# FFN gate and up products by one level of a seven-product Strassen form, and the next supertile's norm applied in the last output quarter

## The diff under test

For all pairs of gate and up chunks but the first three of each supertile, the 2x2 block product (rows gate and up, K in two halves of 8 blocks, columns the two token halves) is computed by the Winograd form of Strassen's method: seven products of 8 matmuls in place of eight, with four sums of weight blocks per pair (`hsum`), four sums of activation blocks per supertile (`h2sums`), and partial results added in PSUM or by DVE. Normalized activations move from `mg` to `B11`, `T3`, `B21`, `B22`. The pairs' weights have two sets of two slots, in the place of the ring's slots, and three sums beside each. The next supertile's squares are still summed between the pairs, but its norm is applied between the chunks of the last output quarter. The last output quarter of the second supertile has two weights loaded early where it had eleven. Modulation products (`ada_some`) move from FFN quarter 0 to the mixer B heads and the output projection.

```diff
+        def hsum(out, in0, in1, op, key=0.0):
+            g.op('dve', lambda e: e.tensor_tensor(out=out.ap, in0=in0.ap, in1=in1.ap, op=op),
+                 reads=[in0, in1], writes=[out], cost=0.155 + in0.ncols * 0.00053, key=key)
...
-        def phaseA_next(s, step):
-            tok0 = s * ST
-            if step < 16:
-                k = step
-                if k == 0:
-                    phaseA_next.q = ring(HT + 8 * KB, 3, 1024, F32)
-                    phaseA_next.x = ring(HT + 20 * KB, 2, 1024, F32)
-                    phaseA_next.xi = 0
-                x = phaseA_next.x()
-                dma('sp', x, xT[k, :, tok0:tok0 + ST], psem[k % 2], writes=[x], nbytes=1 << 19)
-                acc = sb(HT + 28 * KB, 1024, F32)
-                q = phaseA_next.q() if k else acc
+        accN = sb(104 * KB, 1024, F32)
+        rsN = sb(40 * KB, 1024, F32)
+        n_s = ring(100 * KB, 2, 512, F32)
+        n_x = ring(76 * KB, 3, 1024, F32)
+        npos = [0]
+
+        def stats_next(s, k):
+            for hf in range(2):
+                x = n_s()
+                c0 = s * ST + hf * 512
+                dma('sp', x, xT[k, :, c0:c0 + 512], psem[npos[0] % 2], writes=[x], nbytes=1 << 18)
+                npos[0] += 1
+                q = x if k else H(accN, hf)
                 act(q, x, AF.Square, key=8)
                 if k:
-                    tt(acc, acc, q, ALU.add, key=8)
-                return
-            k = step - 16
-            rs = sb(202 * KB, 1024, F32)
+                    tt(H(accN, hf), H(accN, hf), q, ALU.add, key=8)
+
+        def apply_next(s, k):
             if k == 0:
                 for hf in range(2):
-                    norm_finish(sb(HT + 28 * KB, 1024, F32), rs, hf)
-            xs = [sb(HT + 24 * KB, 1024, F32), sb(HT + 28 * KB, 1024, F32)]
-            for hf in range(2):
-                if k < 12:
-                    x = H(xs[k % 2], hf)
-                else:
-                    x = sb(206 * KB, 256, F32)
-                if k < 12:
-                    dma('sp', x, xT[k, :, tok0 + hf * 512: tok0 + hf * 512 + 512], psem[2 + (k % 2) * 2 + hf], writes=[x], nbytes=1 << 18)
-                    tt(x, x, H(rs, hf), ALU.mult, key=8)
-                    act(H(hT[k], hf), x, AF.Identity, bias=col(mod, k), scale=col(a1, k), key=8)
-                else:
-                    for qt in range(2):
-                        c0 = hf * 512 + qt * 256
-                        dma('sp', x, xT[k, :, tok0 + c0: tok0 + c0 + 256], csem[9], writes=[x], nbytes=1 << 17)
-                        tt(x, x, rs.cols(c0, c0 + 256), ALU.mult, key=8)
-                        act(hT[k].cols(c0, c0 + 256), x, AF.Identity, bias=col(mod, k), scale=col(a1, k), key=8)
+                    norm_finish(accN, rsN, hf)
+            x = n_x()
+            dma('sp', x, xT[k, :, s * ST:s * ST + ST], psem[2 + k % 3], writes=[x], nbytes=1 << 19, key=-8)
+            tt(x, x, rsN, ALU.mult)
+            act(hT[k], x, AF.Identity, bias=col(mod, k), scale=col(a1, k))
...
                 if s == 0:
-                    ada_some(2)
+                    ada_some(3)
...
-            accD = sb(HT, 1024, F32)
-            rsD = sb(HT + 4 * KB, 1024, F32)
-            d_q = ring(HT + 8 * KB, 3, 512, F32)
-            d_t = ring(HT + 14 * KB, 4, 512, F32)
+            accD = sb(HT + 16 * KB, 1024, F32)
+            rsD = sb(HT + 20 * KB, 1024, F32)
+            d_q = ring(186 * KB, 3, 512, F32)
+            d_t = ring(HT + 24 * KB, 4, 512, F32)
+            B11, B21, T1, T2, B22, T3, T4 = [sb(HT + 8 * KB * i, 4096, BF16) for i in range(7)]
+
+            def ck(t, k, n=1):
+                return t.cols(512 * k, 512 * (k + n))
+            h2 = [(ck(B11, k), ck(T3, k)) for k in range(8)] + [(ck(B21, k), ck(B22, k)) for k in range(8)]
...
-                    act(H(mg[fc], hf), t_, AF.Identity, bias=col(mod, 48 + fc), scale=col(a2, fc))
+                    act(H(h2[fc], hf), t_, AF.Identity, bias=col(mod, 48 + fc), scale=col(a2, fc))
+
+            def h2sums():
+                for o_, a, b, op in ((T1, T3, B11, ALU.subtract), (T2, B22, T1, ALU.subtract),
+                                     (T4, B21, T2, ALU.subtract), (T3, B22, T3, ALU.subtract)):
+                    for k in range(0, 8, 4):
+                        hsum(ck(o_, k, 4), ck(a, k, 4), ck(b, k, 4), op)
...
+                if s == 0 and fc < 8:
+                    ada_some(1)
...
+            def wfirst(off, i, src):
+                t = sb(off * KB, 2048, BF16)
+                dma('pool', t, src, rsem[i], writes=[t], nbytes=1 << 20, key=-20.0)
                 return t
...
-                    dense_half(wg, mg, hf, lambda hf, p: act(sg, p, AF.Silu))
-                    dense_half(wu, mg, hf, lambda hf, p: tt(H(actT[j], hf), p, sg, ALU.mult))
+                    sg = sg2[hf]
+                    dense_half(wg, h2, hf, lambda hf, p: act(sg, p, AF.Silu))
+                    dense_half(wu, h2, hf, lambda hf, p: tt(H(actT[j], hf), p, sg, ALU.mult))
+
+            wpairs = [0]
+
+            def product(p, w, t, first):
+                for k0 in range(0, 8, GK):
+                    fns = [(lambda e, k=k: e.matmul(p.ap, w.ap[:, k * 128:(k + 1) * 128], ck(t, k).ap,
+                                                    start=(first and k == 0), stop=(k == 7), skip_group_check=True))
+                           for k in range(k0, k0 + GK)]
+                    mm(fns, [w.cols(k0 * 128, (k0 + GK) * 128), ck(t, k0, GK)] + ([] if first and k0 == 0 else [p]), [p],
+                       0.2154 * GK)
+                    g.K += 0.2154 * GK
+
+            def hidden_pair(j, hc):
+                n = wpairs[0] % 2
+                wpairs[0] += 1
+                a1_, a2_ = [wfirst(16 + 8 * n + 4 * i, 2 * n + i, w_fi_d[44 * i + hc]) for i in range(2)]
+                a11, a12, a21, a22 = [w.cols(c, c + 1024) for w in (a1_, a2_) for c in (0, 1024)]
+                s1, s2, s4 = [sb((32 + 6 * n + 2 * i) * KB, 1024, BF16) for i in range(3)]
+                x, y, z = [bank(3 * n + i) for i in range(3)]
+                u1, u2, u5 = [sb((194 + 6 * n + 2 * i) * KB, 512, F32) for i in range(3)]
+                hsum(s1, a21, a22, ALU.add)
+                hsum(s2, s1, a11, ALU.subtract)
+                hsum(a21, a11, a21, ALU.subtract)
+                hsum(s4, a12, s2, ALU.subtract)
+                product(x, a11, B11, True)
+                act(u1, x, AF.Copy)
+                product(y, a12, B21, True)
+                tt(u1, y, u1, ALU.add)
+                act(u1, u1, AF.Silu)
+                product(z, s1, T1, True)
+                act(u5, z, AF.Copy)
+                product(x, s2, T2, False)
+                act(u2, x, AF.Copy)
+                product(z, s4, B22, False)
+                tt(u2, z, u2, ALU.add)
+                act(u2, u2, AF.Silu)
+                product(x, a21, T3, False)
+                tt(u5, x, u5, ALU.add)
+                tt(H(actT[j], 1), u5, u2, ALU.mult)
+                product(x, a22, T4, False)
+                tt(H(actT[j], 0), x, u1, ALU.mult)
...
+                def lastw(fc, key):
+                    t = sb(100 * KB + 2816 * fc if fc < 2 else HT + 2816 * (fc - 2), 1408, BF16)
+                    dma('pool', t, w_fo_d[fc, :, q * 1408:(q + 1) * 1408], qsem[fc], writes=[t],
+                        nbytes=128 * 1408 * 4, key=key)
+                    return t
                 if q == 3 and s + 1 == NST:
-                    wq = []
-                    for fc in range(11):
-                        wq.append(sb(HT + 2816 * fc, 1408, BF16))
-                        dma('pool', wq[fc], w_fo_d[fc, :, q * 1408:(q + 1) * 1408], qsem[fc], writes=[wq[fc]],
-                            nbytes=128 * 1408 * 4, key=12.0 * fc)
+                    wq = [lastw(fc, 12.0 * fc) for fc in range(2)]
                 for j in range(11):
                     hc = q * 11 + j
                     if q == 0 and j == 0:
-                        w6 = [wload(w_fi_d[0], 2048), wload(w_fi_d[44], 2048)]
-                        w6 += [wextra(0, w_fi_d[1]), wextra(1, w_fi_d[45])]
-                        w6 += [wload(w_fi_d[2], 2048), wload(w_fi_d[46], 2048)]
+                        w6 = [wextra(0, w_fi_d[0]), wextra(1, w_fi_d[44])]
+                        w6 += [wfirst(32, 4, w_fi_d[1]), wfirst(36, 5, w_fi_d[45])]
+                        w6 += [wfirst(40, 6, w_fi_d[2]), wfirst(28, 3, w_fi_d[46])]
                         for hf in range(2):
                             for i in range(3):
                                 hidden(i, i, (hf,), w6[2 * i], w6[2 * i + 1])
+                        h2sums()
                     elif q > 0 or j > 2:
-                        wg, wu = wload(w_fi_d[hc], 2048), wload(w_fi_d[44 + hc], 2048)
-                        hidden(j, hc, (0, 1), wg, wu)
-                    if s == 0 and q == 0:
-                        ada_some(2 if j in (3, 5, 7) else 1)
-                    if s + 1 < NST and q > 0 and nexta[0] < 32:
```

(48 more changed lines are left out.)

## The computation

```python
h = rmsnorm(x, norm1_w) * (1.0 + sc1) + sh1
x = x + gt1 * hybrid_mixer(h, ...)                 # two recurrent mixers, merged, projected
h = rmsnorm(x, norm2_w) * (1.0 + sc2) + sh2        # (2048 tokens, 2048)
gate, up = jnp.split(h @ w_ffn_in, 2, axis=-1)     # 2048 -> 2 x 5632
x = x + gt2 * ((jax.nn.silu(gate) * up) @ w_ffn_out)
return rmsnorm(x, final_norm_w)
```

## The kernel as it stood

| | us |
|---|---|
| median of 3 runs | 3744.11 (3742.96 to 3747.14) |
| profiled execution, slowest of 8 cores | 3747.5 (span; cores 3732.2 to 3747.5) |
| TensorE matmul busy | 3663.7 (98% of the span) |
| DVE busy | 1378.2 (37%) |
| ACT busy | 917.7 (24%) |
| chain that ended last | 91% PE, 6% DMA |

### One profiled run, no edit

The page is one execution under the profiler, slowest core; times in us unless marked ns, Lnnn a source line. Parts: engine busy times, 40 slices in busy tenths (PEclk is TensorE's granted clock), DMA queues, the critical chain, the costliest instruction groups (busy, mean ns, idle before and its releaser), DMA issues.

```text
span 3747.5 us, 47424 instructions; the slowest of 8 cores (3732.2 to 3747.5 us)
## 1 busy us (share of the span) xinstructions
PE 3663.7 (98%) x18216; PEld 1695.0 (45%) x18216; DVE 1378.2 (37%) x2286; ACT 917.7 (24%) x1366; POOL 404.1 (11%) x724
## 2 busy tenths in 40 slices
PE   6889999999999999999999999999999999999997
PEld 2344454444444444444444444444444444444445
DVE  2287776523642112231265564221242110202116
ACT  3287442111420000210136532211132000000015
POOL 1111001111011001010000000011101000100004
PEclk7899999999999999999999999999999999999999
DMA  9977659967495445554475444455646444544432
GB/s 190 155 112 122 99 96 151 169 124 141 74 184 103 83 69 86 127 102 80 80 144 107 77 75 73 68 93 99 136 85 102 71 84 68 87 73 70 84 63 91
DMA packets 152958, 383.65 MB, mean 102 GB/s; under 512 B 38817, under 2 KB 48801, under 8 KB 152737
## 3 DMA queue, kind: packets, MB, share of 16 engines
q0 software_dynamic: 98928, 314.98, 51.4%
q1 hardware_dynamic: 53810, 65.65, 6.4%
HBM read 672.44 MB, written 16.78 MB: 184 GB/s over the span
## 4 chain that ended last, share of the span: by engine, by line
PE 91%; DMA 6%; DVE 1%; issue 1%; ACT 1%; SPq 0%; POOL 0%; DVEq 0%; ACTq 0%; POOLq 0%
PE PS L458 83%; PE PS L769 5%; DMA SB<-w_ada_l 3%; DMA SB<-w_ada_c 1%; DVE SB L407 1%; DMA SB<-xT 1%; DMA SB<-w_fi_l 0%; PE PS L895 0%; PE PS L918 0%; ACT SB L383 0%; PE PS L912 0%; SPq L424 0%; PE PS L929 0%; DVE SB L387 0%; PE PS L518 0%
## 5 line engine op out<-in xcount | busy, mean ns | idle before, releaser
L458 PE MATMUL PS<-SB 128*128 128x512 bf16 (+2 forms) x15360 | 3279.9, 375 | 16.1 <-DVE SB L407 10.0
L458 PEld LDWEIGHTS PS<-SB 128*128 128x128 bf16 x15360 | 1487.7, 98 | 1766.5 <-issue 63.5
L383 ACT ACTIVATE SB<-PS 128x512 f32<-128x512 f32 (+1 forms) x594 | 347.9, 595 | 2247.4 <-PE PS L458 2038.8
L387 DVE TENSOR_TENSOR SB<-PS,SB 128x512 bf16<-128x512 f32 (+1 forms) x266 | 177.7, 670 | 1070.6 <-PE PS L458 957.3
L407 DVE SCALAR_TENSOR_TENSOR SB<-PS,SB 128x512 f32<-128x512 f32 (+3 forms) x432 | 302.2, 708 | 479.0 <-PE PS L458 422.2
L383 ACT ACTIVATE SB<-SB 128x512 f32<-128x512 f32 (+6 forms) x600 | 368.8, 654 | 440.2 <-DVE SB L407 250.6
L407 DVE SCALAR_TENSOR_TENSOR SB<-SB,PS 128x128 f32<-128x128 f32 (+3 forms) x452 | 209.0, 463 | 434.2 <-PE PS L458 406.0
L387 DVE TENSOR_TENSOR SB<-SB 128x512 f32<-128x512 f32 (+7 forms) x518 | 317.2, 631 | 138.3 <-ACT SB L383 77.5
L407 DVE SCALAR_TENSOR_TENSOR SB<-SB 128x2048 bf16<-128x2048 bf16 (+2 forms) x172 | 240.2, 1416 | 89.4 <-DMA SB<-w_ada_l 84.8
L769 PE MATMUL PS<-SB 128*128 128x512 bf16 x1024 | 236.4, 385 | 5.5 <-ACT SB L383 4.8
L383 ACT ACT_TABLE_LOAD x156 | 200.1, 1283 | 124.3 <-PE PS L458 64.0
(11 more groups left out here) (43 smaller groups left out, 467.4 us busy)
## 6 DMA issues: line engine op xcount, KB each, us to landing
SB<-w_fi_l POOLq DMA_DIRECT2D x176, 512.0 KB, 5.5
SB<-w_in_l POOLq DMA_DIRECT2D x134, 512.0 KB, 6.6
SB<-w_fo_l POOLq DMA_DIRECT2D x128, 352.0 KB, 5.0
SB<-w_ada_l POOLq DMA_DIRECT2D x76, 512.0 KB, 8.7
SB<-xT SPq DMA_DIRECT2D x64, 512.0 KB, 10.8
SB<-w_o_l POOLq DMA_DIRECT2D x32, 512.0 KB, 10.5
SB<-w_v_l POOLq DMA_DIRECT2D x30, 512.0 KB, 6.0
SB<-w_ada_c POOLq DMA_DIRECT2D x20, 512.0 KB, 21.0
```

Source lines behind the costliest of these rows:

```text
L383: return g.op('act', lambda e: e.activation(out=out.ap, in_=in_.ap, func=func, **kw), reads=[in_] + aps, writes=[out], cost=cost, key=key, ...
L387: return g.op('dve', lambda e: e.tensor_tensor(out=outap if outap is not None else out.ap, in0=in0ap if in0ap is not None else in0.ap, in1 ...
L458: fns = [(lambda e, k=k: e.matmul(p.ap, w.ap[:, k * 128:(k + 1) * 128], H(acts[k], hf).ap, start=(k == 0), stop=(k == nk - 1))) for k in ks]
```

## Measured

The edit saved 3.1% of the run time.

| | before | after |
|---|---|---|
| median of 4 runs, us | 3745.34 | 3628.9 |
| ratio, 95% interval | | 0.9686 (0.9669 to 0.9703) |
| profiled execution, slowest core, us | 3747.5 | 3627.6 |
| profiled execution, mean of eight cores, us | 3740.2 | 3613.4 |
| TensorE matmul busy, us | 3663.7 | 3499.1 (333 matmul records are missing on this core; 3516 to 3522 on the six cores that have all) |

The change makes the kernel 116 us faster. Executions in which the cores of one die ran at a lower granted clock are left out of every comparison, which leaves two of the experiments too few runs for an interval; they are read from their profiled cores instead.

What follows compares the result with a forecast made beforehand. TensorE, busy throughout the pairs and output quarters, was taken as the bound: 3744 us, less 141 for removed matmuls, plus 27 for losses at seams, norm handover and late output weights, gave 3630 us, range 3603 to 3685.

Steps and rivals of the forecast that it cites:

- The term of 141 us: In the gate and up pairs: 82 pairs lose 8 of 64 matmuls each, 656 x 0.215 = 141 us off the path.
- No loss inside a pair: Within each 12.0 us pair, added DVE work of 8.3 to 9.7 us fits and the next pair's products fill gaps.
- The DVE work behind that step: Per pair: five reads of PSUM or products at 0.69 us and four sums totalling 4.9 us, 8.3 us in all.
- The way to slower: In every pair DVE's sums delay its PSUM reads and TensorE stands 2.1 us: 3775 us; chance of slower 0.05.
- The 20 us at seams: At 14 seams, slots shared with output chunks come free late, so weights land late: about 1.5 us each, 20 us.
- the end's late output weights: At the kernel's end, output weights loaded late cost about 2 us more.
- The 5 us for the norm's new place: Last output quarter: 16 loads of x beside the weights take 58 of about 75 us, so 5 us at the handover.
- The total of the losses: Over the whole kernel: seams 20 us, norm handover 5 us and late output weights 2 us, counted as 27 us.

## Review

### Why the prediction was right, and where its losses were wrong

The forecast was 3630 us, the time 3628.9 us. The main cause of the gain is the smaller number of matmuls: eight 128x512 matmuls fewer in each of 82 pairs, on an engine that was and stays busy there almost without a break. In the second supertile's FFN, which holds half of them and little else that changed, the stage fell from 942.4 to 872.4 us, 70.0 us for 328 matmuls. With one product of each pair computed twice, and all the new sums and copies left in place, the kernel took 3770.6 us, 137 to 142 us more.

**The term of 141 us held.** Twice 70.0 us is 140 us, against a forecast of 656 x 0.215.

**"No loss inside a pair" held nearly.** The pairs run at 0.216 us a weight load, as before, and the added sums and PSUM reads cost about 2 us in the whole of the second FFN stage (943.9 against 942.4 us with 64 matmuls a pair; 2.3 us once the lower clock named below is allowed for). In the first FFN TensorE's waits for DVE in the 41 pairs add up to 1.9 to 4.9 us on the eight cores. The DVE work behind that step was over-sized: four sums of 1024 columns were put at 1.22 us each from an f32 row, and as bf16 sums they took 0.686 us, so a pair has 6.2 us of such work and not 8.3. The way to slower, in which TensorE stands 2.1 us in each pair behind DVE, did not come about.

**The 20 us at seams failed.** The step was 1.5 us at each of fourteen changes between pairs and output chunks, because weights would land late in two sets of slots. The second supertile's FFN has half of these seams, and also the end's late output weights, put at 2 us; it gave back under 1 us in all (328 x 0.2157 = 70.7 us removed, 70.0 us gained; the lower clock named below hides some 0.8 us more), and 2.4 and 2.7 us in two variants of the changed kernel (874.1 and 874.4 us). On the slowest core the pairs' matmuls waited 0.3 us in the whole run for weights and 2.9 us for sums of them. Loads with a median of 6.1 us (gate and up) and 4.8 us (output) into two sets of slots kept ahead of 12 us pairs. In the first supertile's FFN some 5 us more than forecast by matmuls are left beside the output quarter. TensorE's waits there come to 4.6 us on the mean of the cores: 2.8 us for DVE's sums and products, 1.2 us for weights, and 5.1 us on the slowest core alone, in one wait in which ScalarE stood in its fixed order before a square of x that had not landed.

**The 5 us for the norm's new place were right in size and mechanism, not in place.** They were put at the handover to the next mixers; the last output quarter of the first supertile takes 4.6 us more than its matmuls, before 0.5 us. x lands late; DVE's product of it stands ahead of the residual updates, so PSUM banks are read late. With the norm moved alone the old kernel showed 4.1 us of excess in the same quarter. With the product one chunk later in DVE's order, and with it later loads of x, the wait of 5.9 us on one core fell to 0.5 us, but half of the quarter's excess stayed and 1.4 us went on into the next mixers.

**The prediction passed over the moved modulation work.** The stretch ahead of the first FFN matmul grew by 11.4 us, 8.2 us of it after the point where the moved work begins. There TensorE waits 4.4 to 6.6 us on each core in the mixer heads, most of it for DVE and ScalarE, where the kernel before has 0 to 1.9 us, and 0.5 to 4.3 us for `w_o`, between whose loads those of the modulation, of 512 KB each, go out. Moved alone in the old kernel this work took 17.5 us in that stretch and gave 5.8 us back in the FFN, 11.7 us net. Put back in the changed kernel it took 9.1 us off the early stretch, put 7.9 us on the FFN, and the whole took 3628 us as before. So about 8 us is its price either way in the changed kernel, where the old one paid 5.8 us in the FFN.

**The sum on the mean core**: -140.0 for the matmuls, +11.4 for the early stretch, -5.8 for the modulation gone from the FFN (measured in the old kernel), +4.1 in the last output quarter, -1.9 in the second supertile's mixers, and +5.4 in the rest of the first FFN, which is what is left over: -126.8 us. In the profiled execution before, four cores ran stretches of 15 us at granted clock 0.81; by estimate that is 1.2 of the -1.9 us, 1.3 us of the first FFN before and 0.8 us of the second, and not the change. The slowest core, which is the metric, stood 7.3 us above the mean before and 14.2 us after, so that its span fell by 119.9 us; 9.8 of the 14.2 us stood already at the 1800th weight load, ahead of all that the change moves. The total of the losses was forecast as 27 us and came out at 25 us (141 - 116) by other terms than those stated; the right total is partly luck. What remains open is why the cores scatter in the first 400 us: up to the 1800th load they took 384 to 391 us before and 383 to 400 us after, with no edit there.

### What to carry to other kernels

Where TensorE is busy almost without a break, price a fast matrix product by the matmuls that it removes at the rate of the stage, and check that the additions fit into the idle time of the other engines at the rate of their own type. Then look for what the change had to evict in order to find room: here the moved modulation and norm cost 6.5 us net (8.2 - 5.8 + 4.1), and the new sums and reads about 2 us in the stage that shows them alone. In a program whose order is fixed ahead of time, an operation that waits for a transfer holds up every PSUM read behind it on its engine (DVE stood 3.25 us for x here, and TensorE 4.03 us for the bank), so look at the idle time before such operations, not only at the transfer's own consumer.

### What the runs showed of the hardware that was not expected

A bf16 sum of two SBUF tensors with 1024 columns took 686 ns and an f32 product of the same width 1219 ns. At the start of the last output quarter, 1780 to 1815 us on core 0, nine weight loads of 352 KB went out beside six loads of x, and the weights took 10.8 us to land where eight alone took 5.2 us before the change:

```profile
SB<-w_fo_l POOLq DMA_DIRECT2D x9, 352.0 KB, 10.8
SB<-xT SPq DMA_DIRECT2D x6, 512.0 KB, 9.9
```

Some waits of TensorE cost more than their own length. On core 0 of the changed kernel it stood 4.28 us for `w_o`, up to 922.2 us; the granted clock fell to 0.50, the lower of its two levels (1.2 GHz), and the first seven matmuls took 0.45 us each in place of 0.216 us. The window behind the wait, columns as in the tables of windows above:

```profile
922.30:925.30 3.00, 3.00 (x8) 1.05 (x9) 0.00 (x0) 0.00 (x0) 0.00 (x0) 0.50 1.04 183
```

With the modulation moved alone in the old kernel the clock was at 0.50 for 3.4 to 10.2 us around these waits on every core. The 4.03 us wait on core 0 in the last output quarter had no such fall: the clock stayed at 1.00.
